# Where the residual sums of four early output tiles are made: VectorE from PSUM, or ScalarE copies and GpSimd additions

## The chip, the cores and the metric

The kernel runs on one core of a Trainium2 chip. The time is the device time of one execution in microseconds (us). The core's engines run their own instruction queues in order and wait for one another by semaphores: PE (TensorE, matrix products, with PEld for its weight loads), DVE (VectorE), ACT (ScalarE), POOL (GpSimd) and SP (SyncE, which issues the DMAs here). PSUM holds what PE makes; SBUF is the working memory.

## The reference

One layer of a transformer trunk in float32 on 2048 rows of 1024 features: three groups of attention heads on one input projection, an output projection with a residual sum, and a squared-ReLU MLP.

```
h = rms_norm(x, g_attn)
sq, sk, sv, mq_a, mkv_a, mk_r, memq = split(h @ w_in)
out_a = sliding-window attention with sinks   # 8 heads of 64, 128 keys (own chunk of 64 and the one before)
out_b = latent attention, chunk-causal        # 4 heads of 96
out_m = attention into 256 memory tokens      # 4 heads of 64
x = x + concat(out_a, out_b, out_m) @ w_o
x = x + square(relu(rms_norm(x, g_ffn) @ w_ff1)) @ w_ff2
```

The part of `mixed @ w_o` that matters here is that of the first half of the columns of `mixed` (`out_a`, 512 of 1024), for the first four tiles of 128 rows, and the sum of that part with `x`.

## The kernel before

Products are made of two parts, high and low: each operand is split into a high part (a copy rounded to the matrix format, mostly by ACT) and a low part (the rest, by DVE or POOL, one subtraction), and a product is three products of parts (`products`, L128).

The kernel has two blocks with a barrier of all engines between them (L1677 and after). The first block, `front`, takes the 16 row tiles through the input projection, the norms, rotations, the sliding-window attention and the latent up-projections. Its `body(i, s)` works at step `s` on tiles `s+1` to `s-3` at once, each in another stage; after the last step `drain(ta, tb, tc)` finishes the last three tiles (13, 14 and 15). The second block makes the latent and memory attention, the rest of the output projection, and the MLP.

`early_visits` puts some work of the output projection into the drain. `E["half"](pe, bank, v, a)` makes on PE the product of tile `v` (0 to 3) with half `a` (512 columns) of the first four row blocks of `w_o`, into one of two PSUM banks `y_bank` (the banks `p_pP` that the input projection used): bank 0 for `a = 0`, bank 1 for `a = 1`. `first_highs` and `first_lows` do both halves of tile 0. The left operand comes from `mix` (tile names `e_swa`, `e_m_hi`, `e_m_lo`), the weights are `e_w_hi` and `e_w_lo`. `E["add"](dve, bank, v, a)` (L334) then adds the bank to the rows of `x` that a DMA brought to `e_x`, and signals `added`; `half` waits until the bank is free again by that signal. `E["store"]` waits for both halves and sends the sums to `x_local`; the last one, for tile 3, is issued behind the barrier.

The order of each engine's queue in the drain is written out by hand in its own `drain`. The names that the prediction follows, for the last tiles `tb` (14) and `tc` (15):

- `prob_sums` and `scale_probs`: DVE sums the exponents (L1313) and POOL multiplies by the inverse (L888, `p_prob`); PE's `turn_probs` waits for it.
- `norm_latents`: three DVE products (L1337 to L1339) into `p_lh`; then POOL's `latent_gains` (L903) multiplies `p_lh` in place; then DVE's `rotate_latents` (L1290 to L1293, the last two wait for the one before); then PE's `turn_latents` (L1548). `latent_roots` (L898, L899) are POOL's roots that `norm_latents` needs.
- `prob_high` (ACT, L1017) and `prob_low` (DVE, L1250, `p_p_lo`) split the turned probabilities; PE's `weigh` (L1529) uses them; ACT's `take_out` (L1058, two copies to `p_mo`) is the last instruction before the barrier.
- `split_m_hi` (ACT, L297) and `split_m_lo` (L301; DVE for even `v`, POOL for odd) prepare the left operand of `half`.
- `value_lows` is POOL's L893, `below_max` DVE's L1279, `exponent` ACT's L1043, `latent_high` ACT's L1063, `latent_low` DVE's L1325.

Of the kernel before, what the change touches and what calls it, by code (L numbers as in the profile page):

```python
# [13 lines left out]
P = 128  # L14
# [217 lines left out]
def early_visits(nc, ctx, A, S, R, x_at):  # L232


    def at(name, shape, off, dt=F32):
        return nc.alloc_sbuf_tensor_at(f"e_{name}", shape, dt, offset=off)
# [3 lines left out]
    def sem(name):  # L240
        sems.append(nc.alloc_semaphore(f"e_{name}"))
        return sems[-1]
# [7 lines left out]
    x2 = [at(f"x2{v}", [P, DM], x_at + 4 * KB * v) for v in range(NE)]  # L250
    swa = [at(f"swa{b}", [P, HP, P], o) for b, o in enumerate((x_at + 16 * KB, (nc.sbuf_usable_end - 2 * KB) // 32 * 32))]
# [3 lines left out]
    y_made, added = sem("y_made"), sem("added")  # L255
# [22 lines left out]
    def store(sp, v):  # L278
        sp.wait_ge(added, 2 * v + 2)
        sp.dma_start(S["x_local"][v * P:(v + 1) * P, :], x2[v][:, :]).then_inc(stored, 16)  # L280
# [18 lines left out]
    def split_m_lo(eng, v, done):  # L299
        eng.wait_ge(m_hi_done, v + 1)  # L300
        eng.tensor_tensor(m_lo[v % 2][:, :, :], swa[v % 2][:, :, :], m_hi[v % 2][:, :, :].bitcast(F32), ALU.subtract).then_inc(done, 1)  # L301
# [18 lines left out]
    def half(pe, bank, v, a):  # L320
        if a == 0:
            m_split_wait(pe, v)
        pe.wait_ge(added, 2 * v + a - 1)
        cols = slice(a * HC, (a + 1) * HC)
        for k in range(HP):
            ins = products(pe, bank, [(m_hi[v % 2][:, k, :], m_lo[v % 2][:, k, :], w_hi[:, k, cols], w_lo[:, k, cols])],
                           first=k == 0, last=k == HP - 1)
        ins.then_inc(y_made, 1)

    def add(dve, bank, v, a):  # L330
        dve.wait_ge(y_made, 2 * v + a + 1)
        dve.wait_ge(x_loaded[v], 16)
        part = x2[v][:, a * HC:(a + 1) * HC]
        dve.tensor_tensor(part, bank, part, ALU.add).then_inc(added, 1)  # L334

    def all_stored(eng):
# [4 lines left out]
                split_m_lo=lambda eng, v: split_m_lo(eng, v, m_lo_pool if v % 2 else m_lo_dve), half=half, add=add,  # L341
# [207 lines left out]
def front(nc, ctx, ident, A, S, W, R, X, E):  # L549
# [10 lines left out]
    with ExitStack() as c:  # L560
# [138 lines left out]
        with nc.Block() as block:  # L699
# [126 lines left out]
            def _(pool):  # L826
# [132 lines left out]
            def _(ac):  # L959
# [110 lines left out]
                def drain(ta, tb, tc):  # L1070
# [21 lines left out]
                    latent_high(ta, 0, pC, l_hi)  # L1092
                    E["split_m_hi"](ac, 2)
# [6 lines left out]
                    latent_high(ta, 1, pD, l_hi)  # L1100
                    prob_high(tb)
# [103 lines left out]
            def _(dve):  # L1205
# [136 lines left out]
                def drain(ta, tb, tc):  # L1342
# [16 lines left out]
                    E["add"](dve, y_bank[0], 0, 0)  # L1359
# [10 lines left out]
                    E["add"](dve, y_bank[1], 0, 1)  # L1370
                    latent_low(ta, 1, pD, l_hi, l_lo)
                    E["add"](dve, y_bank[0], 1, 0)
# [6 lines left out]
                    E["add"](dve, y_bank[1], 1, 1)  # L1379
# [4 lines left out]
                    E["add"](dve, y_bank[0], 2, 0)  # L1384
                    latent_low(tb, 0, pC, l_hi, l_lo)
                    E["add"](dve, y_bank[1], 2, 1)
# [4 lines left out]
                    E["add"](dve, y_bank[0], 3, 0)  # L1391
                    latent_low(tc, 0, pC, last_hi, last_lo)
                    E["add"](dve, y_bank[1], 3, 1)
# [1840 lines left out]
```

## Time and profile before

| | |
|---|---|
| time, median of three runs | 2145.8 us (2144.2 to 2150.09) |
| span of the profiled execution, first to last instruction | 2144.5 us |
| time of the profiled execution beside its span | none is listed; the span lies within the times of the runs |
| PE, busy share of the span | 98% |
| DVE, ACT, POOL, busy share of the span | 66%, 49%, 52% |
| TensorE's clock granted, mean of the span | 0.994 |
| last input projection to the barrier (the drain) | about 386 to 437.5 us |
| first matmul behind the barrier | 439.23 us |

PE is the engine that is nearly always busy. What a change in the drain is worth is read from the waits in the drain, since the block behind it starts with the barrier. In a timeline, the bracket at a row's end is the time for which the engine did nothing just before the instruction, and the instruction whose signal ended that.

### The profile page before, as it was taken

The page shows a single profiled execution, that of the slowest core. Times are in us where ns is not written, and L with a number is a line of the kernel's source. Part 1 is how long each engine was busy: PE and PEld are TensorE (multiplying, and loading weights), DVE is VectorE, ACT ScalarE, POOL GpSimd, SP SyncE. Part 2 cuts the span into 40 slices and gives each one's busy share as a digit, 9 for nine tenths or more (in the row PEclk, how much of TensorE's full clock was granted, in tenths as well). Part 3 has the DMA queues.
Part 4 walks back from the last instruction along what each step waited for, and adds up shares of the span by engine and source line. Part 5 has one row for each costly group of instructions (what it writes and reads, how often), then busy time and mean ns, then how long its engine had stood idle before and what let it go on. Part 6 is the DMA issues. An engine that isn't in the chain of part 4 may idle for free.

```text
span 2144.5 us, 30841 instructions
## 1 busy us (share of the span) xinstructions
PE 2100.6 (98%) x9992; PEld 1739.9 (81%) x9992; DVE 1412.9 (66%) x2095; ACT 1043.7 (49%) x1870; POOL 1107.3 (52%) x899
## 2 busy tenths in 40 slices
PE   8999999899999999989999999999999999999999
PEld 6899999777777777768888878888888888888887
DVE  5788888977666655596666796666635644354463
ACT  6566666567777767653333543333323233222221
POOL 2566666646475757586666676666346710020220
PEclk9999999999999999999999999999999999999999
DMA  7133233688585756764444754444677752244363
GB/s 248 42 108 99 84 110 118 210 243 261 173 258 181 221 181 197 252 202 161 161 161 150 243 176 162 161 143 137 231 245 265 262 189 98 99 138 142 133 221 113
DMA packets 293439, 374.20 MB, mean 174 GB/s; under 512 B 27149, under 2 KB 187117, under 8 KB 291518
## 3 DMA queue, kind: packets, MB, share of 16 engines
q1 hardware_dynamic: 293310, 372.56, 53.6%
q8 instruction: 71, 1.16, 0.2%
q14 instruction: 58, 0.48, 0.1%
HBM read 247.28 MB, written 125.19 MB: 174 GB/s over the span
## 4 chain that ended last, share of the span: by engine, by line
PE 55%; DVE 0%; issue 0%
PE bank L128 55%; DVE f_w_lo L1888 0%; DVE f_r L2166 0%
## 5 line engine op out<-in xcount | busy, mean ns | idle before, releaser
L128 PE MATMUL bank<-f_t_hi,f_w_hi 128*128 128x512 f32 x896 | 349.4, 390 | 8.1 <-DVE f_w_lo L1888 2.7
L128 PE MATMUL bank<-f_t_hi,f_w_lo 128*128 128x512 f32 x896 | 348.6, 389 | 0.0
L128 PE MATMUL bank<-f_t_lo,f_w_hi 128*128 128x512 f32 x896 | 348.6, 389 | 0.0
L128 PE MATMUL bank<-f_w_hi,f_a_hi 128*128 128x512 f32 x896 | 348.5, 389 | 0.0
L128 PE MATMUL bank<-f_w_lo,f_a_hi 128*128 128x512 f32 x896 | 348.5, 389 | 0.0
L128 PE MATMUL bank<-f_w_hi,f_a_lo 128*128 128x512 f32 x896 | 348.5, 389 | 0.0
L2766 POOL TENSOR_TENSOR a_p_lo<-a_prob,a_p_hi 128x512 fp32r<-128x512 f32 (+1 forms) x192 | 233.4, 1227 | 151.3 <-DVE a_p_hi L2930 54.9
L2043 POOL TENSOR_TENSOR f_r<-f_r,f_y 128x512 f32<-128x512 f32 x24 | 42.0, 1787 | 325.0 <-DMA f_r<-s_x 325.0
L2145 DVE TENSOR_TENSOR f_a_lo<-f_a_raw,f_a_hi 128x1024 fp32r<-128x1024 f32 x112 | 159.0, 1419 | 71.9 <-ACT f_a_hi L2068 71.7
L128 PEld LDWEIGHTS bank<-f_t_hi,f_w_hi 128*128 128x128 f32 x896 | 168.2, 188 | 45.8 <-issue 9.2
L128 PEld LDWEIGHTS bank<-f_t_hi,f_w_lo 128*128 128x128 f32 x896 | 168.2, 188 | 35.0
L128 PEld LDWEIGHTS bank<-f_w_hi,f_a_lo 128*128 128x128 f32 x896 | 168.2, 188 | 35.0
L128 PEld LDWEIGHTS bank<-f_t_lo,f_w_hi 128*128 128x128 f32 x896 | 168.2, 188 | 34.9
L128 PEld LDWEIGHTS bank<-f_w_hi,f_a_hi 128*128 128x128 f32 x896 | 168.2, 188 | 34.9
L128 PEld LDWEIGHTS bank<-f_w_lo,f_a_hi 128*128 128x128 f32 x896 | 168.2, 188 | 34.9
L2068 ACT ACTIVATE f_a_hi<-f_a_raw 128x1024 fp32r<-128x1024 f32 x112 | 117.5, 1049 | 81.5 <-DMA f_a_raw<-s_aop 81.5
L2000 POOL TENSOR_TENSOR f_s<-f_a,f_a 128x512 f32<-128x512 f32 x32 | 50.2, 1569 | 204.0 <-DVE f_a L2135 186.7
L128 PE MATMUL p_pP<-w_in_hi,p_xT_hi 128*128 128x512 f32 (+2 forms) x384 | 145.6, 379 | 3.0 <-DVE w_in_lo L479 2.5
L2066 ACT ACTIVATE f_w_hi<-f_w_raw 128x512 fp32r<-128x512 f32 x64 | 40.5, 632 | 221.8 <-DMA f_w_raw<-in_w_ff 159.7
L128 PE MATMUL bank<-a_p_hi,a_vals 128*66 128x512 f32 (+2 forms) x384 | 141.2, 372 | 1.9 <-POOL a_p_lo L2766 1.5
L128 PE MATMUL p_pP<-w_in_hi,p_xT_lo 128*128 128x512 f32 (+2 forms) x384 | 142.9, 372 | 0.0
L128 PE MATMUL p_pP<-w_in_lo,p_xT_hi 128*128 128x512 f32 (+2 forms) x384 | 142.5, 371 | 0.0
(350 smaller groups left out, 4828.0 us busy)
## 6 DMA issues: line engine op xcount, KB each, us to landing
f_a_raw<-s_aop SPq DMA_DIRECT2D x112, 512.0 KB, 4.4
w_raw<-in_w_ff SPq DMA_DIRECT2D x64, 512.0 KB, 5.3
s_aop<-f_a SPq DMA_DIRECT2D x128, 256.0 KB, 4.4
s_aop<-f_s SPq DMA_DIRECT2D x96, 256.0 KB, 2.2
f_w_raw<-in_w_ff SPq DMA_DIRECT2D x64, 256.0 KB, 5.8
f_t_raw<-s_hop SPq DMA_DIRECT2D x14, 1024.0 KB, 8.7
f_r<-in_w_ff SPq DMA_DIRECT2D x48, 256.0 KB, 6.2
a_vals<-s_v SPq DMA_DIRECT2D x40, 264.0 KB, 4.7
```

Source lines behind the costliest of these rows:

```text
L128: ins = pe.matmul(out, a, b, start=(first and j == 0), stop=(last and j == n - 1))
L2000: pool.tensor_tensor(s1[b][:, :], a21[b][:, :], a22[b][:, :], ALU.add).then_inc(a_summed, 1)
L2043: pool.tensor_tensor(xs(q, b), xs(q, b), y[:, b, :], ALU.add).then_inc(x_summed, 1)
L2066: ac.activation(w2_hi[w][:, :], right_raw(s), ACT.Copy).then_inc(w2_hi_done, 1)
L2068: ac.activation(a_hi[a][:, :], a_raw[a][:, :], ACT.Copy).then_inc(a_hi_done, 1)
L2145: dve.tensor_tensor(a_lo[a][:, :], a_raw[a][:, :], a_hi[a][:, :].bitcast(F32), ALU.subtract).then_inc(a_lo_done, 1)
L2766: pool.tensor_tensor(p_lo[s % RP][:, c0:], prob[s % R32][:, c0:], p_hi[s % RP][:, c0:].bitcast(F32), ALU.subtract).then_inc(lo_done, 1)
```

## The change

For the four early tiles, DVE no longer adds the PSUM banks to `e_x`. ACT copies each bank as it is to a new SBUF tile `e_y_raw` (two buffers of 128x1024, laid over `xT_hi` and `xT_lo` of the last input tile, which are no longer needed), and signals `y_kept`, by which PE's `half` now takes a bank as free. POOL then adds both halves of a tile in one instruction of 128x1024, and signals `added` once for a tile. The copies and additions stand at places written into ACT's and POOL's queues. From the third tile on a copy waits until the addition that used its buffer is done.

```diff
+    y_raw = [at(f"y_raw{b}", [P, DM], x_at + 18 * KB + 4 * KB * b) for b in range(2)]
...
     def store(sp, v):
-        sp.wait_ge(added, 2 * v + 2)
+        sp.wait_ge(added, v + 1)
...
     def half(pe, bank, v, a):
         if a == 0:
             m_split_wait(pe, v)
-        pe.wait_ge(added, 2 * v + a - 1)
+        pe.wait_ge(y_kept, 2 * v + a - 1)
...
-    def add(dve, bank, v, a):
-        dve.wait_ge(y_made, 2 * v + a + 1)
-        dve.wait_ge(x_loaded[v], 16)
-        part = x2[v][:, a * HC:(a + 1) * HC]
-        dve.tensor_tensor(part, bank, part, ALU.add).then_inc(added, 1)
+    def keep(ac, bank, v, a):
+        ac.wait_ge(y_made, 2 * v + a + 1)
+        if v >= 2:
+            ac.wait_ge(added, v - 1)
+        ac.activation(y_raw[v % 2][:, a * HC:(a + 1) * HC], bank, ACT.Copy).then_inc(y_kept, 1)
+
+    def add(pool, v):
+        pool.wait_ge(y_kept, 2 * v + 2)
+        pool.wait_ge(x_loaded[v], 16)
+        pool.tensor_tensor(x2[v][:, :], y_raw[v % 2][:, :], x2[v][:, :], ALU.add).then_inc(added, 1)
```

In the queues, POOL's from `latent_roots(tb)` to the barrier. Before (`e_m_lo` is `split_m_lo(3)`; the first `p_prob` and `p_lh` are of `tb`, the second of `tc`):

```order
L888 TENSOR_TENSOR p_prob<-p_prob,p_sums 128x8x128 [waits p_w_dve,p_l_pool]
L903 TENSOR_TENSOR p_lh<-p_lh,p_g_lat 128x768 [waits p_l_dve]
L301 TENSOR_TENSOR e_m_lo_60<-e_swa_70,e_m_hi_58 128x512 [waits e_m_hi_done,p_l_pool]
L893 TENSOR_TENSOR p_lv<-p_lkv,p_lv 128x4x64 [waits p_l_act,p_lv_hi_done]
L898 TENSOR_SCALAR p_stat_l<-p_stat_l 128x8 [waits p_l_dve]
L899 TENSOR_TENSOR p_stat_l<-p_stat_l,p_consts 128x8 [waits p_l_pool]
L888 TENSOR_TENSOR p_prob<-p_prob,p_sums 128x8x128 [waits p_w_dve,p_l_pool]
L903 TENSOR_TENSOR p_lh<-p_lh,p_g_lat 128x768 [waits p_l_dve]
```

Now, with the four additions as L340:

```order
L340 TENSOR_TENSOR e_x_65<-e_y_raw_69,e_x_65 128x1024 [waits e_x_loaded0,e_y_kept,p_l_pool]
L894 TENSOR_TENSOR p_prob<-p_prob,p_sums 128x8x128 [waits p_w_dve]
L909 TENSOR_TENSOR p_lh<-p_lh,p_g_lat 128x768 [waits p_l_dve]
L340 TENSOR_TENSOR e_x_66<-e_y_raw_70,e_x_66 128x1024 [waits e_x_loaded1,e_y_kept,p_l_pool]
L302 TENSOR_TENSOR e_m_lo_60<-e_swa_72,e_m_hi_58 128x512 [waits e_m_hi_done]
L899 TENSOR_TENSOR p_lv<-p_lkv,p_lv 128x4x64 [waits p_l_act,p_lv_hi_done]
L904 TENSOR_SCALAR p_stat_l<-p_stat_l 128x8 [waits p_l_dve]
L905 TENSOR_TENSOR p_stat_l<-p_stat_l,p_consts 128x8 [waits p_l_pool]
L894 TENSOR_TENSOR p_prob<-p_prob,p_sums 128x8x128 [waits p_w_dve,p_l_pool]
L340 TENSOR_TENSOR e_x_67<-e_y_raw_69,e_x_67 128x1024 [waits e_x_loaded2,e_y_kept]
L909 TENSOR_TENSOR p_lh<-p_lh,p_g_lat 128x768 [waits p_l_dve]
L340 TENSOR_TENSOR e_x_68<-e_y_raw_70,e_x_68 128x1024 [waits e_x_loaded3,e_y_kept,p_l_pool]
```

An addition has come in ahead of `scale_probs(tb)`, one ahead of `split_m_lo(3)`, one between `scale_probs(tc)` and `latent_gains(tc)`, and one at the end.

ACT's queue from `square_keys(tc)` on, before:

```order
L1050 ACTIVATE p_sq_lk<-p_pC 128x256
L297 ACTIVATE e_m_hi_58<-e_swa_70 128x512 [waits e_y_made,e_swa_loaded1]
L1043 ACTIVATE p_prob<-p_prob 128x8x129 [waits p_w_dve]
L1063 ACTIVATE p_l_hi<-p_pC 128x384 [waits p_l_turned,p_l_stored0]
L1058 ACTIVATE p_mo<-p_pD 64x512 [waits p_mo_stored0,p_weighed]
L1058 ACTIVATE p_mo<-p_pD 64x512
L1063 ACTIVATE p_l_hi<-p_pD 128x384 [waits p_l_turned,p_l_stored1]
L1017 ACTIVATE p_p_hi<-p_pD 128x1024 [waits p_weighed,p_p_turned]
L1063 ACTIVATE p_last_hi_71<-p_pC 128x384 [waits p_l_turned]
```

Now, with copies as L335:

```order
L335 ACTIVATE e_y_raw_70<-p_pP 128x512 [waits e_y_made]
L298 ACTIVATE e_m_hi_58<-e_swa_72 128x512 [waits e_y_made,e_swa_loaded1]
L1053 ACTIVATE p_prob<-p_prob 128x8x129 [waits p_w_dve]
L335 ACTIVATE e_y_raw_69<-p_pP 128x512 [waits e_added,e_y_made]
L1073 ACTIVATE p_l_hi<-p_pC 128x384 [waits p_l_turned,p_l_stored0]
L1068 ACTIVATE p_mo<-p_pD 64x512 [waits p_mo_stored0,p_weighed]
L1068 ACTIVATE p_mo<-p_pD 64x512
L335 ACTIVATE e_y_raw_69<-p_pP 128x512 [waits e_added,e_y_made]
L1073 ACTIVATE p_l_hi<-p_pD 128x384 [waits p_l_turned,p_l_stored1]
L335 ACTIVATE e_y_raw_70<-p_pP 128x512 [waits e_added,e_y_made]
L1027 ACTIVATE p_p_hi<-p_pD 128x1024 [waits p_weighed,p_p_turned]
L335 ACTIVATE e_y_raw_70<-p_pP 128x512 [waits e_added,e_y_made]
```

Before these, ACT has three more copies: both of tile 0 ahead of `split_m_hi(2)`, and the first of tile 1 ahead of `prob_high(tb)`. Here, `keep(1,1)` stands ahead of `split_m_hi(3)`, `keep(2,0)` behind `exponent(tc)`, `keep(2,1)` behind `take_out(tb)`, and the two of tile 3 around `prob_high(tc)`.

DVE's queue loses the eight additions L334, and the rest of it keeps its order. PE's order is unchanged; only the signal that frees a bank is another.

## Rows read from the trace of the kernel before

**Rows 1.** The page's part 1: busy us, share of the span, instructions.
```profile
PE 2100.6 (98%) x9992; PEld 1739.9 (81%) x9992; DVE 1412.9 (66%) x2095; ACT 1043.7 (49%) x1870; POOL 1107.3 (52%) x899
```

**Rows 2.** Windows of the drain: us, busy per engine, PEclk, DMA share, GB/s.
```profile
406.88:411.83 4.95, 3.97 (x21) 3.13 (x22) 4.79 (x11) 2.73 (x7) 2.79 (x4) 1.00 0.73 214
411.83:427.40 15.57, 15.14 (x87) 12.81 (x88) 15.02 (x26) 6.22 (x12) 8.89 (x7) 1.00 0.64 204
427.40:437.50 10.10, 8.85 (x50) 7.25 (x50) 7.65 (x15) 3.30 (x6) 3.27 (x2) 1.00 0.59 183
```

**Rows 3.** Timeline of PE: start, us, instruction, idle before it and its releaser.
```profile
411.83 0.30 PE L1505 MATMUL p_pG<-p_k_hi,p_q_st 128*128 128x128 f32 x1 [0.98 <-DVE p_q_st L1236]
...
421.99 0.55 PE L1548 MATMUL p_pC<-ident,p_lh 128*128 128x128 f32 x3
...
427.40 0.47 PE L128 MATMUL p_pP<-e_w_hi,e_m_hi 128*128 128x512 f32 x1 [0.36 <-DVE e_x L334]
...
434.59 0.36 PE L1529 MATMUL p_pD<-p_p_hi,p_v_mix 128*64 128x256 f32 x1
...
439.23 0.77 PE L3017 MATMUL bank<-a_kp_hi,a_q_hi 65*128 65x256 f32 x2 [2.98 <-PEq L1679]
```

**Rows 4.** Timeline of ACT in the drain.
```profile
419.30 0.63 ACT L297 ACTIVATE e_m_hi<-e_swa 128x512 fp32r<-128x512 f32 x1
...
436.29 1.20 ACT L1058 ACTIVATE p_mo<-p_pD 64x512 f32<-64x512 f32 x2 [0.87 <-PE p_pD L1529]
```

**Rows 5.** Timeline of DVE in the drain.
```profile
420.08 0.43 DVE L1292 TENSOR_TENSOR p_lh<-p_lh,p_tab_l 128x256 f32<-128x256 f32 x1
420.54 1.40 DVE L1293 TENSOR_TENSOR p_lh<-p_lh,p_lturn 128x256 f32<-128x256 f32 x1
421.97 0.69 DVE L334 TENSOR_TENSOR e_x<-p_pP,e_x 128x512 f32<-128x512 f32 x1
422.58 1.22 DVE L1279 TENSOR_TENSOR p_prob<-p_pG,p_tops 128x1024 f32<-128x1024 f32 x1
...
428.23 1.03 DVE L1337 TENSOR_TENSOR p_lh<-p_lq,p_stat_l 128x384 f32<-128x384 f32 x1
...
431.73 0.29 DVE L1290 TENSOR_TENSOR p_lturn<-p_lh,p_tab_l 128x128 f32<-128x128 f32 x1 [1.47 <-POOL p_lh L903]
...
433.18 1.23 DVE L1250 TENSOR_TENSOR p_p_lo<-p_pD,p_p_hi 128x1024 fp32r<-128x1024 f32 x1
```

**Rows 6.** Timeline of POOL in the drain.
```profile
413.19 1.90 POOL L888 TENSOR_TENSOR p_prob<-p_prob,p_sums 128x1024 f32<-128x1024 f32 x1 [2.63 <-DVE p_sums L1314]
...
420.07 1.58 POOL L301 TENSOR_TENSOR e_m_lo<-e_swa,e_m_hi 128x512 fp32r<-128x512 f32 x1 [1.71 <-ACT e_m_hi L297]
...
424.94 0.20 POOL L898 TENSOR_SCALAR p_stat_l<-p_stat_l 128x8 f32<-128x8 f32 x1 [2.42 <-DVE p_stat_l L1321]
...
426.94 1.90 POOL L888 TENSOR_TENSOR p_prob<-p_prob,p_sums 128x1024 f32<-128x1024 f32 x1
429.87 1.82 POOL L903 TENSOR_TENSOR p_lh<-p_lh,p_g_lat 128x768 f32<-128x768 f32 x1 [1.03 <-DVE p_lh L1339]
```

**Rows 7.** Line L334 by itself: durations in ns, first and last start.
```profile
L334 DVE TENSOR_TENSOR e_x<-p_pP,e_x x8: 681/687/692, 406.9 to 435.5; 128x512 f32<-128x512 f32 x8
```

**Rows 8.** Groups by form, ACT, 24 to 437 us: busy us, mean ns.
```profile
L1039 ACT ACTIVATE p_lkv<-p_pC 128x512 f32<-128x512 f32 x16 | 9.7, 607 | 0.3 <-PE p_pC L1487 0.3
```

**Rows 9.** Groups by form, POOL, whole span.
```profile
L2766 POOL TENSOR_TENSOR a_p_lo<-a_prob,a_p_hi 128x512 fp32r<-128x512 f32 x144 | 189.9, 1329 | 123.5 <-ACT a_p_hi L2825 42.6 <-DVE a_p_hi L2930 36.8 <-ACT a_prob L2822 16.4
...
L2043 POOL TENSOR_TENSOR f_r<-f_r,f_y 128x512 f32<-128x512 f32 x24 | 42.0, 1787 | 325.0 <-DMA f_r<-s_x 325.0
...
L2766 POOL TENSOR_TENSOR a_p_lo<-a_prob,a_p_hi 128x256 fp32r<-128x256 f32 x32 | 26.5, 834 | 13.6 <-DVE a_p_hi L2930 11.7 <-issue 1.0 <-PE bank L128 0.9
```

**Rows 10.** Windows of PE around an earlier fall of the clock.
```profile
391.60:394.30 2.70, 0.74 (x6) 1.00 0.81 236
394.30:401.30 7.00, 5.88 (x22) 0.52 0.93 262
```

More of the change, by code:

```diff
@@ L254, in early_visits @@
     m_hi_done, m_lo_dve, m_lo_pool = sem("m_hi_done"), sem("m_lo_dve"), sem("m_lo_pool")
-    y_made, added = sem("y_made"), sem("added")
+    y_made, y_kept, added = sem("y_made"), sem("y_kept"), sem("added")
     x_loaded, stored = [sem(f"x_loaded{v}") for v in range(NE)], ctx.enter_context(nc.semaphore("e_stored"))
@@ L340, in early_visits @@
                 split_w_lo=lambda eng, k: split_w_lo(eng, k, w_lo_done), split_m_hi=split_m_hi,
-                split_m_lo=lambda eng, v: split_m_lo(eng, v, m_lo_pool if v % 2 else m_lo_dve), half=half, add=add,
+                split_m_lo=lambda eng, v: split_m_lo(eng, v, m_lo_pool if v % 2 else m_lo_dve), half=half, keep=keep, add=add,
                 first_highs=first_highs, first_lows=first_lows,
@@ L922, in drain @@
                     latent_roots(tb, l)
+                    E["add"](pool, 0)
                     scale_probs(tb)
                     latent_gains(tb, l)
+                    E["add"](pool, 1)
                     E["split_m_lo"](pool, 3)
@@ L929, in drain @@
                     scale_probs(tc)
+                    E["add"](pool, 2)
                     latent_gains(tc, l)
+                    E["add"](pool, 3)
                 def body(i, s):
@@ L1092, in drain @@
                     latent_high(ta, 0, pC, l_hi)
+                    for a in range(2):
+                        E["keep"](ac, y_bank[a], 0, a)
                     E["split_m_hi"](ac, 2)
@@ L1100, in drain @@
                     latent_high(ta, 1, pD, l_hi)
+                    E["keep"](ac, y_bank[0], 1, 0)
                     prob_high(tb)
@@ L1107, in drain @@
                     square_keys(tc, l)
+                    E["keep"](ac, y_bank[1], 1, 1)
                     E["split_m_hi"](ac, 3)
                     exponent(tc)
+                    E["keep"](ac, y_bank[0], 2, 0)
                     wait(ac, l_stored[0], 32 * tb.n)
@@ L1112, in drain @@
                     take_out(tb)
+                    E["keep"](ac, y_bank[1], 2, 1)
                     wait(ac, l_stored[1], 32 * tb.n)
                     latent_high(tb, 1, pD, l_hi)
+                    E["keep"](ac, y_bank[0], 3, 0)
                     prob_high(tc)
+                    E["keep"](ac, y_bank[1], 3, 1)
                     for j, src in enumerate((pC, pG)):
@@ L1358, in drain @@
                     rotate_heads(tc, n)
-                    E["add"](dve, y_bank[0], 0, 0)
                     l = Chain(dve, l_dve, tb.n, L_DVE)
@@ L1369, in drain @@
                     prob_sums(tb, w)
-                    E["add"](dve, y_bank[1], 0, 1)
                     latent_low(ta, 1, pD, l_hi, l_lo)
-                    E["add"](dve, y_bank[0], 1, 0)
                     norm_latents(tb, l)
@@ L1378, in drain @@
                     rotate_latents(tb)
-                    E["add"](dve, y_bank[1], 1, 1)
                     below_max(tc, w)
@@ L1383, in drain @@
                     prob_sums(tc, w)
-                    E["add"](dve, y_bank[0], 2, 0)
                     latent_low(tb, 0, pC, l_hi, l_lo)
-                    E["add"](dve, y_bank[1], 2, 1)
                     norm_latents(tc, l)
@@ L1390, in drain @@
                     prob_low(tc)
-                    E["add"](dve, y_bank[0], 3, 0)
                     latent_low(tc, 0, pC, last_hi, last_lo)
-                    E["add"](dve, y_bank[1], 3, 1)
                     latent_low(tc, 1, pG, last_hi, last_lo)
```

## Prediction

> **What bounds the kernel now.** I read the page's engine table first. PE is busy for 98% of the span, so only stretches in which PE waits can give time back or take more [rows 1]. The changed code runs once, in the drain that follows the last input projection, so I cut that drain into three windows [rows 2]. Over 406.88 to 427.40 PE lacks 0.98 + 0.43 = 1.41 us of being always busy. Over 427.40 to 437.50 it lacks 1.25 us, most of it after its last matmul. DVE looks as full as PE there (15.02 of 15.57 us), which makes its eight additions look expensive. The timeline of PE shows that they are not [rows 3]: one wait of 0.36 us at 427.40 is put down to an addition (`e_x`, L334). After the last products come 2.98 us in which the engines meet at the barrier and the next block begins (439.23).
>
> The end of the drain is therefore the thing to follow. Backwards from the barrier: ScalarE's two copies `p_mo` (L1058) end at 436.29 + 1.20 = 437.49 [rows 4]; they need the products of `weigh(tc)`, which begin at 434.59 [rows 3]; these need `p_p_lo` (L1250), which DVE ends at 433.18 + 1.23 = 434.41; that stands in DVE's queue right behind `rotate_latents(tc)`, which begins at 431.73 after 1.47 us of idling for GpSimd's `p_lh` (L903) [rows 5]; and L903 runs from 429.87 to 431.69 [rows 6]. From L903 to the end there is 434.59 - 434.41 = 0.18 us of slack. So the late drain hangs on a chain GpSimd, DVE, PE, ScalarE, and not on DVE's additions.
>
> **What the change removes.** Eight additions of 687 ns on DVE [rows 7]. With work right behind them they hold the queue for 0.61 us each (421.97 to 422.58) [rows 5], 4.9 us in all. What of it reaches PE: at 427.40 the 0.36 us, as bank 0 then comes free by a ScalarE copy; and ahead of `score(tc)` (411.83, after 0.98 us of waiting for `p_q_st`) [rows 3], where DVE gets ahead by 0.6 us but must still wait for ScalarE's key copies, so I take 0.2 us (estimate; ends 0 and 0.6).
>
> **What it adds on ScalarE.** Eight copies of 128x512 from PSUM; the nearest row, L1039 of the same size and source, has 607 ns [rows 8]. That is 4.9 us on an engine that is busy for 6.22 of the middle window's 15.57 us and 3.30 of the last one's 10.10 [rows 2], so it lies in idle time. Two copies stand ahead of something: `keep(1,1)` ahead of `split_m_hi(3)`, now at 419.30 [rows 4], which makes that 0.5 us late, while its consumer `half(3,0)` runs at 427.40; and `keep(3,1)` ahead of the last latent copies, which have until `weigh(tc)`. I cost both at nothing; without the idle time it would be 0.6 us a copy.
>
> **What it adds on GpSimd.** Four additions of 128x1024, a form that the trace doesn't show. By the two sizes of L2766, 834 ns for 256 and 1329 ns for 512, it is 0.495 us for each 256 more: 1.329 + 2 x 0.495 = 2.32 us [rows 9]. The low end is 1.90 us, `p_prob` of 128x1024, whose second input repeats one number over a row [rows 6]; the high end is twice the 1787 ns of L2043, 3.57 us [rows 9]. I take 2.32, since L2766 too has two full SBUF inputs. In the Trainium skill, GPSIMD Engine Reference, section 3.1, an fp32 addition of 2048 elements takes 4497 ns, which would make this one 2.25 us (an estimate from that page) and the sum below 2.27 instead of 2.34.
>
> Each addition stands in front of something in GpSimd's queue.
> - `add(0)` stands ahead of `scale_probs(tb)`, which now begins at 413.19 after 2.63 us of idling for DVE [rows 6]. 2.32 us fit; at 3.57 it would cost 0.9.
> - `add(1)` stands ahead of `split_m_lo(3)` and starts when `keep(1,1)` ends, near 419.85 (the copy begins where 419.30 stands now, 0.2 us earlier by the step above, and takes 0.61), just as DVE runs `rotate_latents(tb)`. Rows show what GpSimd does to DVE there: L1293 takes 1.40 us beside GpSimd's `e_m_lo` of 420.07 to 421.65, where L1292, as large, takes 0.43 [rows 5, 6]. `e_m_lo` let L1292 finish and then held L1293 until 0.29 us before its end. L1337 shows the same: 1.03 us, ending 0.42 after `p_prob`. Held by a 2.32 us addition that gets in at about 420.3, L1293 ends near 422.9 instead of 421.94. PE's `turn_latents(tb,0)`, at 421.99, waits for it, so PE loses 0.9 us there. DVE itself is then 0.95 - 0.61 = 0.35 us late, and with it the sums for which GpSimd's L898 waits at 424.94; I take 0.2 us for it (estimate; ends 0 and 0.35), which is passed on to `scale_probs(tc)`.
> - `add(2)` stands between `scale_probs(tc)` and L903. It needs `keep(2,1)`: PE has `half(2,1)` behind it at 427.04 now, so 0.9 us later and with a 0.61 us copy that is done before 428.6, and `add(2)` starts as soon as `scale_probs(tc)` ends, near 429.05. Now L903 starts 1.03 us after it (428.84 to 429.87), because it needs L1337 to L1339 of DVE. If the addition comes to run after L1339, L903 waits 2.32 us more. If it gets in behind L1337, L1338 and L1339 wait for it: some 0.3 us worse still, and PE stands about 2 us before `turn_probs(tc)`. Either way the whole addition lies on the path.
> - `add(3)` is last in the queue and needs `keep(3,1)`. `half(3,1)` ends about 0.4 us ahead of 434.59 now; 0.9 - 0.36 later and with the copy it is 435.3. The addition ends near 437.7, while `p_mo` moves to 439.8. Nothing.
>
> The sum along the chain to the barrier: 0.2 (late `scale_probs(tc)`) + 2.32 - 0.18 (slack) = **+2.3 us**. PE's 0.9 us at 422 isn't added, since it runs beside this chain. With 1.90 it is 1.9, with 3.57 it is 3.6. The next block starts with its own loads and products behind the barrier, so the shift is kept to the end. The profiled execution's span is 2144.5 us, and no time around it is listed; with 2.3 it is 2146.8. The median of the runs shown, 2145.8, is 1.3 us above that span, so the prediction is 2148.1, **0.11% slower**, which a measurement of this kernel (good to about 0.3%, 6.4 us) will hardly tell from no change.
>
> **The rivals.**
> 1. DVE's relief decides, and GpSimd's additions are hidden: 0.36 + 0.2 = 0.6 us faster, 2145.2. For it speaks DVE's filled window [rows 2]; against it that L903 follows `add(2)` in order, and that no row makes the addition shorter than 1.90 us, where GpSimd idles only 1.03 us [rows 6].
> 2. The clock falls. In 394.3 to 401.3 it is 0.52, almost wholly the lower of its levels, 1.2 and 2.4 GHz; just before, PE had 0.74 us of work in 2.70 [rows 10]. At full clock the 5.88 us of work would have been about 2.8 less. If PE stands 2 us before `turn_probs(tc)`, the same may follow: 2.3 + 2.8 = 5.1, 2150.9. Against it: the 0.98 us of idling before 411.83 left the clock at 1.00 [rows 2, 3].
> 3. `add(3)` takes the port ahead of the last step of `rotate_latents(tc)`. That step begins about 0.5 us ahead of 433.18 now and 2.3 later, at 435.0, only 0.3 us ahead of `add(3)`; if it comes second, `p_p_lo` waits one more addition: 2.3 + 2.3 = 4.6, 2150.4. In the Trainium skill, SBUF — State Buffer, section "SBUF: two separate sides", a port pair that both engines use goes to whichever instruction starts first, for its whole length, and a VectorE instruction with two SBUF inputs is of the kind that is blocked. By that rule this step would wait for a full addition if it is second; the long rows of L1293 and L1337 agree with it.
> 4. Clearly slower: GpSimd's queue paces the whole drain, and each of the four additions lies on the path in full: 4 x 2.32 = 9.3 us, 2155.1. It decides from 6.4 / 4 = 1.6 us of each. Against it: GpSimd is busy for 8.89 of 15.57 us and 3.27 of the last 10.10 [rows 2], and `add(0)` fits an idle stretch.
>
> **How the numbers follow.** The forecast has 0.55, rival 1 0.18, rival 2 0.12, rival 3 0.10, rival 4 0.05. The range goes from rival 1 less 1 us for the scatter of the runs, 2144.2, past rivals 2 and 3 by as much, 2152. The forecast alone is 2147.7 (the low price) to 2149.4 (the high one). Rival 4 lies beyond 0.3%, and rival 2 or 3 at the high price comes near it: slower 0.07, same 0.91, and 0.02 for faster, which no row bears out.
>
> **What would show it.** After: no L334 rows on DVE; eight copies near 0.61 us on ScalarE; four additions near 2.3 us on GpSimd; L1293 of `tb` over 2 us long and PE idle before `turn_latents(tb,0)`; no wait at `half(3,0)`; L903 of `tc` more than 3 us after `scale_probs(tc)`; the next block's first matmul near 441.5 instead of 439.23. It is wrong if L903 of `tc` still starts by 430, if the additions take under 1.5 us, or if the next block's first matmul stands at or before 439.2.

## The result and the profile after

| | before | after |
|---|---|---|
| time, median of 16 runs each (us) | 2146.39 (2144.2 to 2150.09) | 2150.38 (2148.43 to 2152.76) |
| ratio, 95% interval | | 1.0018 (1.0011 to 1.0024) |
| span of the profiled execution (us) | 2144.5 | 2148.9 |
| time of that execution (us) | not listed | 2150.74 |
| first matmul behind the barrier (us) | 439.23 | 444.84 |

The change costs 0.18%, 3.9 us (2.4 to 5.2 by the interval). The direction and the range of the forecast hold. Its size, +2.3 us, is too small, and the change can be told from none, which the forecast doubted: the interval leaves out 1. In the table of engines, the answer to [rows 1], DVE's time is 6 us longer although it has eight instructions fewer:

```profile
PE 2103.8 (98%) x9992; PEld 1742.7 (81%) x9992; DVE 1419.2 (66%) x2087; ACT 1047.5 (49%) x1878; POOL 1115.0 (52%) x903
```

The timeline of PE in the drain, after [rows 3]. L1515, L1558, L1581, L1539 are the lines of `score`, `turn_latents`, `turn_probs` and `weigh`, ten more than before:

```profile
408.31 0.66 PE L1570 MATMUL p_pG<-ident,p_nrm 128*128 128x128 f32 x4 [1.42 <-DVE p_nrm L1322]
...
413.11 0.30 PE L1515 MATMUL p_pG<-p_k_hi,p_q_st 128*128 128x128 f32 x1 [0.84 <-DVE p_q_st L1254]
...
425.39 0.55 PE L1558 MATMUL p_pC<-ident,p_lh 128*128 128x128 f32 x3 [2.17 <-DVE p_lh L1311]
...
431.52 0.49 PE L1558 MATMUL p_pD<-ident,p_lh 128*128 128x128 f32 x3
431.76 0.48 PE L128 MATMUL p_pP<-e_w_hi,e_m_hi 128*128 128x512 f32 x1
...
435.93 1.09 PE L1581 MATMUL p_pD<-ident,p_prob 128*128 128x128 f32 x8 [1.15 <-DVE p_l_lo L1343]
...
444.84 0.47 PE L3027 MATMUL bank<-a_kp_hi,a_q_hi 65*128 65x256 f32 x2 [2.99 <-PEq L1689]
```

Two rows of PE in the kernel before, needed to set these against:

```profile
426.52 0.52 PE L1548 MATMUL p_pD<-ident,p_lh 128*128 128x128 f32 x3
...
430.32 1.09 PE L1571 MATMUL p_pD<-ident,p_prob 128*128 128x128 f32 x8
```

This execution is 1.43 us late already at 408.31 (before: 406.88), ahead of the first addition; in the ten traces of this case that point lies between 406.07 and 408.58, so this is taken as scatter. From there the lateness grows to 5.61 us at the barrier, so 4.18 us are the change's in this pair of traces. Where they arise, in differences of starts after and before: -0.15 at `score(tc)`; +2.12 up to `turn_latents(tb,0)`, where PE now stands 2.17 us; +1.60 from there to `turn_latents(tb,1)` (6.13 us for 4.53); +0.61 to `turn_probs(tc)` (4.41 for 3.80). Behind that nothing. The last +0.61 is two things: `half(3,0)` begins 0.24 us behind `turn_latents(tb,1)` (431.76) instead of 0.88 (427.40), since its wait for DVE is gone, which is -0.64; and from there to `turn_probs(tc)`, ahead of which PE now stands 1.15 us, it takes 4.17 us instead of 2.92, which is +1.25.

DVE and POOL show what stands behind the first and the last of these. DVE, after [rows 5]; L1310 and L1311 are the last two steps of `rotate_latents`, L1355 to L1357 `norm_latents`:

```profile
421.31 2.62 DVE L1310 TENSOR_TENSOR p_lh<-p_lh,p_tab_l 128x256 f32<-128x256 f32 x1
423.96 1.37 DVE L1311 TENSOR_TENSOR p_lh<-p_lh,p_lturn 128x256 f32<-128x256 f32 x1
...
432.10 0.56 DVE L1355 TENSOR_TENSOR p_lh<-p_lq,p_stat_l 128x384 f32<-128x384 f32 x1 [2.19 <-PE p_pD L1558]
432.58 2.62 DVE L1356 TENSOR_TENSOR p_lh<-p_lkv,p_stat_l 128x256 f32<-128x256 f32 x1
...
437.86 0.42 DVE L1310 TENSOR_TENSOR p_lh<-p_lh,p_tab_l 128x256 f32<-128x256 f32 x1
```

POOL, after [rows 6]; the additions are L340:

```profile
411.47 2.38 POOL L340 TENSOR_TENSOR e_x<-e_y_raw,e_x 128x1024 f32<-128x1024 f32 x1
414.43 1.90 POOL L894 TENSOR_TENSOR p_prob<-p_prob,p_sums 128x1024 f32<-128x1024 f32 x1 [0.58 <-DVE p_sums L1332]
...
421.26 2.38 POOL L340 TENSOR_TENSOR e_x<-e_y_raw,e_x 128x1024 f32<-128x1024 f32 x1 [1.67 <-issue]
423.60 1.45 POOL L302 TENSOR_TENSOR e_m_lo<-e_swa,e_m_hi 128x512 fp32r<-128x512 f32 x1
...
432.39 2.52 POOL L340 TENSOR_TENSOR e_x<-e_y_raw,e_x 128x1024 f32<-128x1024 f32 x1 [0.75 <-ACT e_y_raw L335]
435.48 1.82 POOL L909 TENSOR_TENSOR p_lh<-p_lh,p_g_lat 128x768 f32<-128x768 f32 x1 [0.57 <-ACT e_y_raw L335]
```

Read the two together. `add(1)` begins at 421.26, 0.05 us ahead of L1310, and ends at 423.64; L1310, which takes 0.42 us when undisturbed (437.86), shows 2.62 and ends 0.29 us after the addition. L1311 is next, but POOL's `e_m_lo` began at 423.60, and L1311 shows 1.37 and ends 0.28 after that. A blocked DVE instruction doesn't show as idle time, it shows as a long row. `add(2)` (432.39 to 434.91) does the same to L1356. L909, on the other hand, doesn't wait for `add(2)` in the queue: it begins at 435.48, 0.08 us after DVE's L1357 ends, and L1357 came right behind the held L1356 (the bracket names a copy of ACT, for which L909 doesn't wait).

ACT's copies lie in idle time; L335 by itself, duration in ns (least, median, most):

```profile
L335 ACT ACTIVATE e_y_raw<-p_pP x8: 578/597/612, 406.8 to 439.8; 128x512 f32<-128x512 f32 x8
```

The windows behind the 2.17 us stand, columns as in [rows 2]:

```profile
426.00:427.00 1.00, 1.00 (x9) 1.00 (x8) 1.00 (x3) 0.29 (x1) 0.00 (x0) 0.80 0.00 0
427.00:428.00 1.00, 1.00 (x5) 0.98 (x5) 0.75 (x4) 1.00 (x2) 0.20 (x1) 0.50 0.00 0
428.00:429.00 1.00, 1.00 (x4) 0.73 (x3) 1.00 (x1) 1.00 (x3) 0.98 (x1) 0.50 0.00 0
429.00:430.00 1.00, 1.00 (x4) 0.81 (x3) 0.84 (x3) 0.69 (x2) 0.92 (x2) 0.50 0.00 0
```

PE is busy in all of them, but the granted clock is 0.50, the lower level of 1.2 GHz, from 427 to 430 (0.99 in the next window): 0.2 + 3 x 0.5 = 1.7 us of work not done, about the +1.60.

### The profile page after: what moved, and what is told of

Read it like the earlier page. It is cut to its first block, busy times and chain, and to the rows that moved or that the text cites. A ratio compares the mean times of both kernels' runs of the same rounds, so it can differ in the third digit from the quotient of the medians.

```text
span 2148.9 us, 30846 instructions
## 1 busy us (share of the span) xinstructions
PE 2103.8 (98%) x9992; PEld 1742.7 (81%) x9992; DVE 1419.2 (66%) x2087; ACT 1047.5 (49%) x1878; POOL 1115.0 (52%) x903
## 4 chain that ended last, share of the span: by engine, by line
PE 55%; DVE 0%; issue 0%
PE bank L128 55%; DVE f_w_lo L1898 0%; DVE f_r L2176 0%
## 5 line engine op out<-in xcount | busy, mean ns | idle before, releaser
L2010 POOL TENSOR_TENSOR f_s<-f_a,f_a 128x512 f32<-128x512 f32 x32 | 45.4, 1420 | 204.3 <-DVE f_a L2145 187.0
L1898 DVE TENSOR_TENSOR f_w_lo<-w_raw,f_w_hi 128x512 fp32r<-128x512 f32 x128 | 148.1, 1158 | 0.9 <-ACT f_w_hi L1894 0.4
```

What stands on the lines that cost most here:

```text
L1898: dve.tensor_tensor(w1_lo[j][:, :, :], left(u, j), w1_hi[j][:, :, :].bitcast(F32), ALU.subtract).then_inc(w_lo_done, 1)
L2010: pool.tensor_tensor(s1[b][:, :], a21[b][:, :], a22[b][:, :], ALU.add).then_inc(a_summed, 1)
```

## The experiments

The theory: what costs is the collision of a GpSimd addition with VectorE instructions that read two SBUF inputs, at two places, `rotate_latents(tb)` and `norm_latents(tc)`. The rivals: the length of GpSimd's queue ahead of L909; ScalarE's copies; the clock. The first four kernels ran on one chip with 31 runs of the kernel before (2146.44), the other four on another with 33 (2146.26). All edits but the last are to the changed kernel.

**1. `add(1)` waits until `rotate_latents(tb)` is done.**

```diff
                     latent_gains(tb, l)
+                    pool.wait_ge(l_dve, (tb.n + 1) * L_DVE)
                     E["add"](pool, 1)
```

> GpSimd waits, ahead of the addition of tile 1, until VectorE has finished rotate_latents(tb); nothing else is changed from the changed kernel. Collision theory (the addition of 2.38 us blocked L1310 for 2.62 us and the low split right behind it blocked L1311 for 1.37 us, PE stood 2.17 us, and then the clock fell): both rotation steps are back at 0.43 us, PE waits less than 0.3 us before turn_latents(tb,0), the clock stays at 1.00 behind it, and the time falls by 1.5 to 3 us against the changed kernel, to about 1.0003 to 1.0011 of the kernel before; what is left comes from the addition of tile 2. Queue theory (what costs is the length of the additions in GpSimd's queue, wherever they meet VectorE): the addition now starts later, so all behind it is later, and the time is that of the changed kernel or up to 1 us more, 1.0018 to 1.0023 of before.

Measured: 2150.09 us (2148.73 to 2151.72), ratio 1.0014 (1.0005 to 1.0023). The steps of `rotate_latents(tb)` take 0.43 us again and PE doesn't stand there. But the time is not measurably below that of the changed kernel. The profiled execution is the slowest of the eleven, so its loss is at the high end. DVE, POOL and PE at `norm_latents(tc)` (here L1356 to L1358), and one window behind the stand, columns as in [rows 2]:

```profile
428.24 2.13 DVE L1357 TENSOR_TENSOR p_lh<-p_lkv,p_stat_l 128x256 f32<-128x256 f32 x1
430.29 2.43 DVE L1358 TENSOR_TENSOR p_lh<-p_kr,p_stat_l 128x128 f32<-128x128 f32 x1
```
```profile
427.81 2.27 POOL L894 TENSOR_TENSOR p_prob<-p_prob,p_sums 128x1024 f32<-128x1024 f32 x1
430.04 2.52 POOL L340 TENSOR_TENSOR e_x<-e_y_raw,e_x 128x1024 f32<-128x1024 f32 x1
```
```profile
433.24 1.97 PE L1582 MATMUL p_pD<-ident,p_prob 128*128 128x128 f32 x8 [3.02 <-DVE p_l_lo L1344]
```
```profile
434.00:435.00 1.00, 1.00 (x7) 1.00 (x5) 0.36 (x2) 0.00 (x0) 0.60 (x1) 0.50 0.95 303
```

L1357 is held by `p_prob` and, as in the changed kernel's `rotate_latents(tb)`, the next step by the next GpSimd instruction, `add(2)`. PE stands 3.02 us at the next place instead; 0.88 us of such a stand is there without `add(2)` too (experiment 3), so about 2.1 us are the addition's. Behind it the clock is at its lower level, 0.50, from 433 to 439, and from `turn_probs(tc)` to `turn_latents(tc,0)` (433.24 to 439.67) PE takes 6.43 us instead of 3.69: 2.74 us more, as rival 2 of the prediction had it. The number expected for the collision theory was missed: with one collision gone the other costs its whole length, and in this execution the fall of the clock comes on top.

**2. As 1, and `add(2)` behind `latent_gains(tc)`**, so that L909 no longer stands behind it.

```diff
                     scale_probs(tc)
-                    E["add"](pool, 2)
                     latent_gains(tc, l)
+                    E["add"](pool, 2)
                     E["add"](pool, 3)
```

> As the run with the gated addition of tile 1, and the addition of tile 2 moved behind latent_gains(tc) in GpSimd's queue, without a wait of its own. Queue theory: L909 of tc no longer has an addition ahead of it, the end of the drain is that of the kernel before, 0.9997 to 1.0003. Collision theory: the addition now starts together with rotate_latents(tc) of VectorE, one of whose steps with two SBUF inputs takes 2.3 to 2.8 us, p_p_lo and weigh(tc) are late by that, and the time is 2 to 2.6 us above the kernel before, 1.0009 to 1.0012.

Measured: 2151.45 us (2150.47 to 2153.05), ratio 1.0025 (1.0015 to 1.0035), the slowest of all. L909 now starts at 429.80, 0.08 us after DVE's last product, as in the kernel before, so the queue doesn't hold it, and yet nothing is gained: `add(2)` and `add(3)` now meet `rotate_latents(tc)` (L1309 to L1312 here). DVE, POOL, PE:

```profile
431.86 2.50 DVE L1310 TENSOR_TENSOR p_lturn<-p_lh,p_tab_l 128x128 f32<-128x128 f32 x1
434.39 0.42 DVE L1311 TENSOR_TENSOR p_lh<-p_lh,p_tab_l 128x256 f32<-128x256 f32 x1
434.86 2.58 DVE L1312 TENSOR_TENSOR p_lh<-p_lh,p_lturn 128x256 f32<-128x256 f32 x1
```
```profile
431.70 2.51 POOL L340 TENSOR_TENSOR e_x<-e_y_raw,e_x 128x1024 f32<-128x1024 f32 x1
434.82 2.34 POOL L340 TENSOR_TENSOR e_x<-e_y_raw,e_x 128x1024 f32<-128x1024 f32 x1 [0.61 <-ACT e_y_raw L335]
```
```profile
437.58 0.87 PE L1559 MATMUL p_pC<-ident,p_lh 128*128 128x128 f32 x3 [3.48 <-DVE p_lh L1312]
```

So the loss of this version is not the queue ahead of L909; what that queue costs by itself is read in experiment 6. The collision theory's number (1.0009 to 1.0012) was too low: two steps were held instead of one, and behind PE's stand of 3.48 us the clock was 0.50 from 438 to 441. This is also rival 3 of the prediction: an addition that begins 0.04 us ahead of the last step of `rotate_latents(tc)`.

**3. Both kept away from the chains:** as 2, and `add(2)` waits until `rotate_latents(tc)` is done.

```diff
                     latent_gains(tc, l)
+                    pool.wait_ge(l_dve, (tc.n + 1) * L_DVE)
+                    E["add"](pool, 2)
                     E["add"](pool, 3)
```

> As the run before, and the addition of tile 2 also waits until rotate_latents(tc) is finished, so none of the additions meets a VectorE instruction with two SBUF inputs. Collision theory: no long rotation step and no PE wait over 0.5 us in the drain but the 1.4 us and 0.9 us that were there before; only the last two additions (2 x 2.4 us from about 433.2 of the old times) end the drain some 0.5 us later than ScalarE's p_mo: 1.0000 to 1.0005 of the kernel before. Queue theory: as fast, or slower by the two additions at the tail, 1.0003 to 1.0011. If ScalarE's copies or the later store of the sums cost something of their own, it shows here as more than 1.0005.

Measured: 2146.91 us (2145.53 to 2151.39), ratio 1.0005 (0.9996 to 1.0014). The 128x256 steps of both rotations take 0.42 us; one step of `norm_latents(tc)` is still held, by `p_prob`, as L1337 was before [rows 5], and PE waits 0.88 us behind it. The two additions that are left lie at the end. DVE, POOL, PE:

```profile
428.87 2.12 DVE L1358 TENSOR_TENSOR p_lh<-p_lkv,p_stat_l 128x256 f32<-128x256 f32 x1
...
434.11 0.42 DVE L1313 TENSOR_TENSOR p_lh<-p_lh,p_lturn 128x256 f32<-128x256 f32 x1
```
```profile
434.67 4.71 POOL L340 TENSOR_TENSOR e_x<-e_y_raw,e_x 128x1024 f32<-128x1024 f32 x2 [1.58 <-DVE p_lh L1313]
```
```profile
441.19 0.76 PE L3029 MATMUL bank<-a_kp_hi,a_q_hi 65*128 65x256 f32 x2 [3.54 <-PEq L1691]
```

POOL now ends last, at 439.38, and PE's wait at the barrier is 3.54 us instead of 2.98. From the matmul at 407.98 that corresponds to 406.88 before, it is 33.21 us to the first matmul behind the barrier, instead of 32.35: 0.86 us more, of which 0.56 are this end.

All copies and all additions are there, and no loss clear of the interval is measured. Whether the 0.5 in a thousand is real, the interval doesn't tell.

**4. PE kept busy:** eight products into bank 1, whose result is overwritten, ahead of `turn_latents(tb,0)`, to hold the clock up through the stand.

```diff
+    def fill(pe, bank, count):
+        pe.wait_ge(y_kept, 4)
+        for k in range(count):
+            pe.matmul(bank, m_hi[0][:, k % HP, :], w_hi[:, k % HP, HC:2 * HC], start=True, stop=True)
...
                     E["half"](pe, y_bank[0], 2, 0)
+                    E["fill"](pe, y_bank[1], 8)
```

> The changed kernel with eight extra products of 128x512 on PE between half(2,0) and turn_latents(tb,0), into the bank that half(2,1) overwrites; their result is used by nothing. They fill 1.8 us of the 2.17 us that PE stands there. Clock theory (1.6 us of the loss is the fall of the clock that follows the stand): the clock stays at 1.00 from 425 to 431 us, the stretch from turn_latents(tb,0) to turn_latents(tb,1) is back from 6.1 to 4.5 us, and the time falls by about 1.0 to 1.6 us, to 1.0011 to 1.0014 of before; the steps L1310 and L1311 stay long. Theory of the stand alone (the clock's fall is hidden behind VectorE's late norm_latents(tc)): the time stays at 1.0018, even if the clock does not fall.

Measured: 2151.02 us (2148.08 to 2153.6), ratio 1.0021 (1.0012 to 1.003): no gain. The profiled execution was the fastest of the eleven, so it isn't typical. In it only one step of `rotate_latents(tb)` is held, to 422.30, and the fills keep PE from `turn_latents(tb,0)` until 423.24. The clock stays at 1.00 from 419 to 438 and `turn_latents(tb,0)` to `(tb,1)` takes 4.51 us, as before the change; but `norm_latents(tc)` then meets `add(2)`, and PE stands there. DVE, PE:

```profile
419.76 2.54 DVE L1316 TENSOR_TENSOR p_lh<-p_lh,p_lturn 128x256 f32<-128x256 f32 x1
...
429.49 2.60 DVE L1361 TENSOR_TENSOR p_lh<-p_lkv,p_stat_l 128x256 f32<-128x256 f32 x1
```
```profile
432.81 1.09 PE L1586 MATMUL p_pD<-ident,p_prob 128*128 128x128 f32 x8 [1.81 <-DVE p_l_lo L1348]
```

With the clock held up the chain only reached `add(2)` sooner, and the time isn't lower. But the fills themselves made PE 0.94 us later here (422.30 to 423.24), so what the clock's fall costs by itself isn't settled by this run.

**5. `add(2)` alone kept away:** the edit of 3 without that of 1.

```diff
                     scale_probs(tc)
-                    E["add"](pool, 2)
                     latent_gains(tc, l)
+                    pool.wait_ge(l_dve, (tc.n + 1) * L_DVE)
+                    E["add"](pool, 2)
                     E["add"](pool, 3)
```

> The changed kernel with only the addition of tile 2 moved behind latent_gains(tc) and made to wait for the end of rotate_latents(tc); the addition of tile 1 stays where it meets rotate_latents(tb). With the run that gates tile 1 alone (1.0014) and the one that gates both (1.0005) it makes a square. Theory of two collisions that hide one another (PE late from the first one makes norm_latents(tc) late, so that the second costs little on top; without the first, the second costs its full price): this run still pays the first, PE stands about 1 to 2.2 us before turn_latents(tb,0), and the time is 1.0008 to 1.0017. Theory that the second collision alone sets the time (what PE loses at 425 us runs beside the chain to the barrier, as the prediction had it): the time is that of both gated, 1.0003 to 1.0007.

Measured: 2148.58 us (2147.65 to 2150.26), ratio 1.0009 (1.0000 to 1.0018), which holds the numbers of both theories. In its trace 0.57 us are again the additions at the end: PE waits 3.55 us at the barrier. POOL's and DVE's code up to `add(1)` is that of the changed kernel, yet here `add(1)` came at 422.07, when the first step (421.81) was running, and held only the second, as it did in the trace of experiment 4. DVE, PE:

```profile
421.81 0.42 DVE L1311 TENSOR_TENSOR p_lh<-p_lh,p_tab_l 128x256 f32<-128x256 f32 x1
422.26 2.50 DVE L1312 TENSOR_TENSOR p_lh<-p_lh,p_lturn 128x256 f32<-128x256 f32 x1
```
```profile
424.82 0.55 PE L1559 MATMUL p_pC<-ident,p_lh 128*128 128x128 f32 x3 [0.80 <-DVE p_lh L1312]
```

Some tenths of a microsecond decide whether one step is held or two, and whether PE stands 0.80 or 2.17 us.

**6. Fills for additions:** two memsets of 128x1024, of `e_x` and `e_y_raw`, where each addition was. The residual sums of the four tiles are left out; waits, signals and copies are those of the changed kernel.

```diff
-        pool.tensor_tensor(x2[v][:, :], y_raw[v % 2][:, :], x2[v][:, :], ALU.add).then_inc(added, 1)
+        pool.memset(x2[v][:, :], 0.0)
+        pool.memset(y_raw[v % 2][:, :], 0.0).then_inc(added, 1)
```

> At the places of the four additions GpSimd fills e_x and e_y_raw with zeros, two fills of 128x1024, which write but read nothing; so the residual sum of the four early tiles is left out. Two fills of 128x512 at 0.52 us each would make it about 2.0 us a tile, near the 2.38 of an addition. Collision theory in its sharp form (VectorE with two SBUF inputs is blocked by a GpSimd instruction that reads SBUF): the steps of rotate_latents(tb) and norm_latents(tc) are back at 0.3 to 0.6 us, PE doesn't stand before turn_latents(tb,0); what is left is the length in GpSimd's queue ahead of L909, some 1.9 us: 1.0005 to 1.0010. If fills block VectorE just as well, the long steps are 2.0 to 2.3 us and the time is 1.0012 to 1.0018. Queue theory without any collision: 1.0014 to 1.0018, with short VectorE steps.

Measured: 2146.3 us (2144.5 to 2147.67), ratio 0.9998 (0.9989 to 1.0007), lower than any of the numbers expected. DVE, POOL and PE:

```profile
420.86 0.43 DVE L1311 TENSOR_TENSOR p_lh<-p_lh,p_tab_l 128x256 f32<-128x256 f32 x1
421.32 0.43 DVE L1312 TENSOR_TENSOR p_lh<-p_lh,p_lturn 128x256 f32<-128x256 f32 x1
...
429.56 0.28 DVE L1358 TENSOR_TENSOR p_lh<-p_kr,p_stat_l 128x128 f32<-128x128 f32 x1
```
```profile
420.78 0.96 POOL L340 MEMSET e_x<- 128x1024 f32 x1 [1.64 <-issue]
421.68 0.96 POOL L341 MEMSET e_y_raw<- 128x1024 f32 x1
...
428.82 0.96 POOL L340 MEMSET e_x<- 128x1024 f32 x1
429.72 0.95 POOL L341 MEMSET e_y_raw<- 128x1024 f32 x1
430.63 1.84 POOL L910 TENSOR_TENSOR p_lh<-p_lh,p_g_lat 128x768 f32<-128x768 f32 x1
```
```profile
435.23 0.33 PE L1540 MATMUL p_pD<-p_p_hi,p_v_mix 128*64 128x256 f32 x1 [0.32 <-DVE p_p_lo L1269]
```

POOL is taken at the same places for 1.9 us each (421.68 - 420.78 + 0.96) instead of 2.4, but it reads nothing, and the rotation's steps beside it take 0.43 us. The time is that of the kernel before, so ScalarE's copies and this use of GpSimd cost nothing that can be measured, and the loss goes with the blocked VectorE steps. The queue is not quite free, though: L910 stands behind its fills until 430.63, 0.79 us after DVE's L1358 has ended, and PE then waits 0.32 us for `p_p_lo`. An addition, 0.5 us longer than two fills, would make that some 0.8 us if it blocked nothing (an estimate from 0.32 + 2.38 - 1.86); no run has it alone.

**7. VectorE adds the copies:** ScalarE's copies stay, and eight additions of 128x512 from `e_y_raw` stand on DVE where they stood before the change; none on POOL.

```diff
-    def add(pool, v):
-        pool.wait_ge(y_kept, 2 * v + 2)
-        pool.wait_ge(x_loaded[v], 16)
-        pool.tensor_tensor(x2[v][:, :], y_raw[v % 2][:, :], x2[v][:, :], ALU.add).then_inc(added, 1)
+    def add(dve, v, a):
+        dve.wait_ge(y_kept, 2 * v + a + 1)
+        dve.wait_ge(x_loaded[v], 16)
+        cols = slice(a * HC, (a + 1) * HC)
+        dve.tensor_tensor(x2[v][:, cols], y_raw[v % 2][:, cols], x2[v][:, cols], ALU.add).then_inc(added, 1)
```

> ScalarE's copies stay, and VectorE adds again, in the old places and halves of 512, but from the copies in SBUF instead of from PSUM; GpSimd has no addition. If ScalarE's part is free, as the prediction had it, the time is 0.9997 to 1.0005 of before. If the copies cost something (their place in ScalarE's queue, the later free banks), 1.0007 to 1.0015. VectorE's additions now have two SBUF inputs, so single ones may wait for a GpSimd instruction; the first of tile 1, behind scale_probs(tb), can be 1 us longer.

Measured: 2148.55 us (2147.62 to 2151.69), ratio 1.0014 (1.0005 to 1.0023). These additions read both inputs from SBUF, where those of the kernel before read one from PSUM, and so two of them are held by `p_prob`; the others take 0.68 to 0.77 us, near the PSUM ones [rows 7]. DVE, and POOL beside the second of the two:

```profile
413.55 1.80 DVE L341 TENSOR_TENSOR e_x<-e_y_raw,e_x 128x512 f32<-128x512 f32 x1
...
428.52 1.93 DVE L341 TENSOR_TENSOR e_x<-e_y_raw,e_x 128x512 f32<-128x512 f32 x1
```
```profile
427.82 2.08 POOL L895 TENSOR_TENSOR p_prob<-p_prob,p_sums 128x1024 f32<-128x1024 f32 x1
```

POOL's `e_m_lo` also met `rotate_latents(tb)`, and PE stood 1.40 us ahead of `turn_latents(tb,0)`. So this run is no measure of the copies; 3 and 6, which have them, are.

**8. Only tile 0 by the new way**, in the kernel before: two copies and `add(0)`; tiles 1 to 3 as before.

```diff
                     latent_roots(tb, l)
+                    E["add0"](pool)
                     scale_probs(tb)
...
                     latent_high(ta, 0, pC, l_hi)
+                    for a in range(2):
+                        E["keep"](ac, y_bank[a], a)
...
                     rotate_heads(tc, n)
-                    E["add"](dve, y_bank[0], 0, 0)
```

> The kernel before, with the new way for tile 0 alone: two ScalarE copies, one GpSimd addition ahead of scale_probs(tb). Collision theory and the prediction agree that it fits an idle stretch of GpSimd and meets only VectorE instructions that read PSUM or one SBUF input: no VectorE step is lengthened beside it, and the time is 0.9996 to 1.0003. Queue theory (each addition costs part of its length): 1.0003 to 1.0006.

Measured: 2146.48 us (2145.16 to 2150.71), ratio 1.0003 (0.9994 to 1.0012). `add(0)` runs from 410.33 for 2.39 us and holds no VectorE step. The tile that meets no chain costs nothing that can be measured, and gains nothing.

No version was measurably faster than the kernel before. Taken as a square, the ratios are 1.0018 with neither addition kept away, 1.0014 with `add(1)`, 1.0009 with `add(2)`, 1.0005 with both. Each has 0.0006 to 0.0009 to both sides, so the square shows the two places to be the larger part together, and not how the loss divides between them.

## Why the prediction was nearly right, and where it failed

- **ScalarE's copies at nothing:** right. Eight of 0.60 us (0.61 forecast), hidden in idle time; experiments 3, 6 and 8 contain some or all of them at no measurable cost. The trace of 3 has a wait of 0.15 us of PE for `take_out(tb)`, which stands behind `keep(2,0)`.
- **DVE's relief of 0.2 us ahead of `score(tc)`, no wait at `half(3,0)`:** right; PE's wait there is 0.84 instead of 0.98 us, and the other is gone, which gives PE 0.64 us between starts. DVE's other additions were covered by PE's work.
- **2.32 us for an addition:** right, 2.38 measured (2.37 to 2.52).
- **`add(0)` fits the idle time:** right; POOL still waits 0.58 us behind it, and experiment 8 prices it at nothing.
- **"PE's 0.9 us at 422 isn't added, since it runs beside this chain":** this is the step that failed, in the path and in the size.
  - The path: the two chains are not side by side. `norm_latents(tc)` writes into the one `p_lh`, which PE's `turn_latents(tb,1)` must have read first (`wait(dve, l_turned, t.n * D_PE)`, L1353), and DVE waits 2.19 us for exactly that (432.10). PE's lateness at `tb` is passed on to the chain of `tc`. PE's own queue passes it on as well: from 421.99 to 434.59 before, 0.36 us at 427.40 is the only wait of PE that the timeline shows [rows 3].
  - The size: the prediction let the first step finish and had one held, 0.9 us; that is what the trace of experiment 5 shows (0.80). In the changed kernel's trace the addition was 0.05 us ahead of the first step, and `e_m_lo` then held the second: PE stood 2.17 us, and with the clock's fall behind it 2.12 + 1.60 = 3.7 us were lost where 0.9 stood. The prediction's own times had this case in them: it starts `add(1)` near 419.85 (its terms give 419.30 - 0.2 + 0.61 = 419.71), ahead of L1292 at 420.08, and yet lets it in at 420.3, behind L1292.
- **"Either way the whole addition lies on the path" of `add(2)`:** right only by one of its two ways, the hold of `norm_latents(tc)`. That costs some 2.1 of PE's 3.02 us in experiment 1. In the changed kernel's trace it is +1.25, since PE was late already. As a place in the queue ahead of L909, the way that the sum was made by, `add(2)` costs nothing in that trace, where L909 follows DVE by 0.08 us; fills of 1.9 us there cost PE 0.32 us (experiment 6).
- **0.2 us for a late `scale_probs(tc)`:** too small for the same reason as the 0.9; counted from the start of the stretch, L894 begins 1.37 us later (429.74 - 408.31 against 426.94 - 406.88).
- **`add(3)` at nothing:** right in this order, where DVE's L1268 has begun by the time it starts (438.78 and 440.54). Rival 3 is real as a mechanism (experiment 2) but didn't occur.
- **Rival 2, the clock:** in the changed kernel's trace it fell behind another stand than the one named, and for 1.60 us where 2.8 were forecast. In experiment 1, with a stand of 3.02 us ahead of `turn_probs(tc)`, it came as described, for 2.74 us. It is a term of the sum in these traces; experiment 4 held it up and the time didn't fall, but its fills cost something themselves.

The sum by the trace, -0.15 + 2.12 + 1.60 + 0.61 = 4.2, and the forecast's 0.2 + 2.32 - 0.18 = 2.3 thus share the collisions and not their terms. That the total is no further off is in part luck: a term that was too large in its place, the whole of `add(2)` in the queue, stood in for one that was left out. Still open: how the loss divides between the two places; the 1.1 us (0.0005) that experiment 3 shows with both collisions gone, which is within its interval of zero, and of which its trace has 0.86; and the price of the clock's fall alone.

## What to carry to other kernels

Work taken from a VectorE that is off the path to GpSimd isn't free of VectorE: look for VectorE instructions with two SBUF inputs that run at the same time, above all chains of short dependent ones, and put the GpSimd instruction where there are none. A gate that makes it wait for the chain's end recovers most of the loss here (1.0018 to 1.0005), but gating or moving one of several leaves the next collision in place, or makes a new one (experiments 1 and 2). Before leaving a loss out of a sum because it lies "beside" the chain, look for the buffer that the two chains share, and for the engine whose queue both pass through.

## What was not expected of the hardware

- Between two dependent VectorE steps the GpSimd instruction that waits gets in: L1310 was held by `add(1)` to 423.93 and L1311, at 423.96, by `e_m_lo`, which had begun at 423.60; L1357 and L1358 of experiment 1 likewise by `p_prob` and `add(2)`. In the drains of these runs no more than two steps are held in a row.
- GpSimd memsets of 128x1024 (0.96 us), which read nothing, held no step: 0.43 us beside them against 2.62 beside an addition. The Trainium skill, SBUF — State Buffer, section "SBUF: two separate sides", says that a VectorE instruction with two SBUF inputs contends only with a GpSimd one that reads SBUF; experiment 6 agrees.
- The holding goes the other way too: `p_prob`, 1.90 us undisturbed, took 2.27 us in experiment 1, where VectorE's L1356 (427.76 to 428.32) had started 0.05 us ahead of it.
- After PE's stand of 2.17 us the granted clock was 0.50 from 427 to 430 with PE busy throughout; after the 1.15 us at 435.93 it stayed at 1.00. After the stands of 3.02 us in experiment 1 and 3.48 us in experiment 2 it was 0.50 as well.
